# Routed experts: weights fetched in 16 KB and 8 KB runs per partition instead of 2 KB and 4 KB

### What is the reference?

```python
def expert_rows(args):                     # xb: rows of one expert, 1024 wide
    xb, e = args                           # w_e_gate, w_e_up: (32, 1024, 512); w_e_down: (32, 512, 1024)
    return (jax.nn.silu(xb @ w_e_gate[e]) * (xb @ w_e_up[e])) @ w_e_down[e]

ys = lax.map(expert_rows, (xs.reshape(n_groups_rows, EXPERT_ROWS, D), grp_e)).reshape(P, D)
contrib = ys[dest].astype(jnp.float32) * w_flat[order][:, None]
return jax.ops.segment_sum(contrib, tok_sorted, num_segments=T).astype(h.dtype)
```

### Which lines change?

The contraction index of gate and up is laid out so that partition p holds rows 8p to 8p+7, whole and next to each other: 8 x 512 values, 16 KB, in one run. Down is laid out as two runs of 8 KB: partition p holds rows 2p and 2p+1 of each half. So that products still meet the right rows, the gather reads every 8th feature of `h` as its stationary operand, and the hidden transpose reads every 2nd feature of `hh`. The bytes loaded, the number of loads and all matmul shapes stay.

```diff
-            gate = a["w_e_gate"][0].rearrange("e (c p) n -> e p c n", p=P)
-            up = a["w_e_up"][0].rearrange("e (c p) n -> e p c n", p=P)
-            down = a["w_e_down"][0].rearrange("e (c p) n -> e p c n", p=P)
+            gate = a["w_e_gate"][0].rearrange("e (p c) n -> e p (c n)", c=KC)
+            up = a["w_e_up"][0].rearrange("e (p c) n -> e p (c n)", c=KC)
+            down = a["w_e_down"][0].rearrange("e (n p j) d -> e p n (j d)", n=2, j=2)
 
             def expert(e, g, i=None):
-                for m, w in enumerate((gate, up, down)):
-                    load(slot(g + m, *((KC, 512) if m < 2 else (4, D))),
-                         w[bass.ds(e, 1)].rearrange("o p c n -> p (o c) n"), g + m, i, 3 * BODY)
+                for m, w in enumerate((gate, up)):
+                    load(ring[:, (g + m) % NS, :], w[bass.ds(e, 1)].rearrange("o p n -> p (o n)"), g + m, i, 3 * BODY)
+                load(ring[:, (g + 2) % NS, :].rearrange("p (n m) -> p n m", n=2),
+                     down[bass.ds(e, 1)].rearrange("o p n m -> p (o n) m"), g + 2, i, 3 * BODY)
...
+            by_feature = h[:, :, :].rearrange("p t (n k) -> p t n k", k=KC)
...
-                        last = pe.matmul(tpb[0][:, c * P:(c + 1) * P], h[:, t, k * P:(k + 1) * P], psel[:, b, t, :],
+                        last = pe.matmul(tpb[0][:, c * P:(c + 1) * P], by_feature[:, t, :, k], psel[:, b, t, :],
                                          start=(t == 0), stop=(t == TT - 1))
...
-                        last = pe.transpose(tpb[1][:, j * P:(j + 1) * P], hh[:, j * P:(j + 1) * P], ident[:, :])
+                        last = pe.transpose(tpb[1][:, j * P:(j + 1) * P],
+                                            hh.rearrange("p (n j) -> p j n", j=2)[:, j, :], ident[:, :])
```

### What did one profiled run look like?

How to read it: one execution, slowest core, us unless ns; L and a number is a source line. 1 busy time by engine, 2 the same in 40 slices (tenths; PEclk the granted TensorE clock), 3 DMA queues, 4 the chain that set the end, 5 groups by cost and what they waited for, 6 DMA issues and landing times.

```text
span 1697.8 us, 20319 instructions
## 1 busy us (share of the span) xinstructions
PE 1479.3 (87%) x8359; PEld 947.4 (56%) x8359; DVE 590.1 (35%) x962; ACT 320.6 (19%) x471; POOL 214.8 (13%) x322
## 2 busy tenths in 40 slices
PE   4899999687699999999999599678999796889996
PEld 1554323344455555555555244437999644489995
DVE  1235653523211111111111300626555416255554
ACT  1101000211000000000000101614333214143331
POOL 1000000002433242332330200010000110000000
PEclk7999999887899999999999799988999898989998
DMA  9889999434399999999999953105464541044620
GB/s 335 303 313 388 387 387 392 162 136 140 127 385 393 394 395 393 394 395 393 394 395 393 329 179 124 50 25 174 173 205 166 203 150 50 25 141 158 221 100 25
DMA packets 206067, 419.92 MB, mean 247 GB/s; under 512 B 5875, under 2 KB 51012, under 8 KB 205891
## 3 DMA queue, kind: packets, MB, share of 16 engines
q1 hardware_dynamic: 201442, 405.50, 65.4%
q0 software_dynamic: 4288, 12.70, 2.3%
q10 hardware_dynamic: 288, 1.05, 0.2%
HBM read 418.12 MB, written 1.11 MB: 247 GB/s over the span
## 4 chain that ended last, share of the span: by engine, by line
PE 68%; DMA 16%; DVE 7%; ACT 3%; issue 3%; SPq 3%; POOL 2%; DVEq 0%; POOLq 0%; ACTq 0%
PE bank L853 15%; PE bank L1218 15%; DMA ring<-in_w_e_up 10%; PE bank L1060 8%; PE bank L1234 7%; DMA ring<-in_w_in 5%; PE bank L1038 4%; PE bank L1096 3%; PE bank L844 3%; PE bank L1026 3%; PE bank L800 2%; PE bank L765 2%; SPq L406 1%; PE bank L823 1%; DMA hT<-in_qk_conv_b 1%
## 5 line engine op out<-in xcount | busy, mean ns | idle before, releaser
L853 PE MATMUL bank<-ring,hT 128*128 128x512 f32 x672 | 297.2, 603 | 7.5 <-DMA ring<-in_w_in 4.0
L1060 PE MATMUL bank<-ring,phase 128*64 128x256 f32 x2048 | 228.3, 379 | 11.3 <-DMA ring<-in_w_e_up 10.4
L853 PEld LDWEIGHTS bank<-ring,hT 128*128 128x128 f32 x672 | 129.1, 194 | 173.6 <-issue 160.7
L1218 PE MATMUL bank<-h_high,w_high_part 128*128 128x256 f32 x704 | 199.8, 284 | 13.9 <-DVE ring_low L2031 13.9
L1060 PEld LDWEIGHTS bank<-ring,phase 128*64 128x64 f32 x2048 | 146.6, 137 | 100.7 <-issue 17.1
L1218 PE MATMUL bank<-h_low,w_high_part 128*128 128x256 f32 x704 | 200.5, 285 | 0.0
L1218 PE MATMUL bank<-h_high,ring_low 128*128 128x256 f32 x704 | 199.5, 283 | 0.0
L2031 DVE TENSOR_TENSOR ring_low<-ring,w_high_part 128x2048 fp32r<-128x2048 f32 x66 | 150.9, 2291 | 88.3 <-ACT w_high_part L1488 76.5
L1218 PEld LDWEIGHTS bank<-h_high,w_high_part 128*128 128x128 f32 x704 | 134.2, 191 | 15.4 <-issue 14.7
L1218 PEld LDWEIGHTS bank<-h_low,w_high_part 128*128 128x128 f32 x704 | 136.6, 194 | 0.7
L1218 PEld LDWEIGHTS bank<-h_high,ring_low 128*128 128x128 f32 x704 | 133.8, 190 | 0.0
(11 more groups left out here) (316 smaller groups left out, 1639.9 us busy)
## 6 DMA issues: line engine op xcount, KB each, us to landing
ring<-in_w_e_gate SPq DMA_DIRECT2D x32, 2048.0 KB, 19.2
ring<-in_w_e_up SPq DMA_DIRECT2D x32, 2048.0 KB, 21.9
ring<-in_w_e_down SPq DMA_DIRECT2D x32, 2048.0 KB, 19.1
ring<-in_ada_w SPq DMA_DIRECT2D x24, 2048.0 KB, 19.0
ring<-in_f_w_in SPq DMA_DIRECT2D x44, 1024.0 KB, 7.0
ring<-in_w_ada SPq DMA_DIRECT2D x12, 2048.0 KB, 14.8
ring<-in_f_w_out SPq DMA_DIRECT2D x22, 1024.0 KB, 5.4
ring<-in_w_in SPq DMA_DIRECT2D x10, 2048.0 KB, 19.8
```

Of the source, the lines that this page charges most:

```text
L853: last = pe.matmul(o[:, :], lhs[:, k, t * P:(t + 1) * P], rhs[:, k, :], start=(k == 0), stop=(k == kc - 1))
L1060: last = pe.matmul(sc[0][64 * n:64 * n + 64, m * 256:(m + 1) * 256], xg[:, b, k, half_ * R:(half_ + 1) * R], s[:, k, n * 256:(n + 1) * 256 ...
L1218: last = pe.matmul(sc[m][:, u * S:(u + 1) * S], w[z][:, k, u, :], (hhi, hlo)[y][:, k, :], start=(k == 0 and z == y), stop=(k == KC - 1 and ...
```

### How long did it take before?

| | |
|---|---|
| median of 3 runs | 1698.79 us |
| span of the profiled execution, first to last instruction | 1697.8 us |
| mean granted TensorE clock, as a share of full speed | 0.941 |
| TensorE busy | 1479.3 us (87%) |
| DMA, all queues, over the span | 247 GB/s |
| DMA, 480 to 700 us | 394 GB/s, TensorE busy 213.31 of 220 us, clock 1.00 |
| DMA, 700 to 900 us | 394 GB/s, TensorE busy 185.45 of 200 us, clock 1.00 |
| first and last gate/up matmul starts | 450.2 and 938.8 us |
| one 2048 KB expert load, issue to landing, median | 19.2 (gate), 21.9 (up), 19.1 us (down) |

### What was predicted before the run?

The prediction took TensorE, then the loads of up, to pace the expert stage; faster loads would leave TensorE pacing it all. 1698.8 less 12.4 us of waits gave 1686.4, stated as 1687 us, range 1682 to 1714.

### Did it help?

The edit cost 3.4% of the run time.

The changed kernel takes 1756.74 us (median of 4 runs, 1753.67 to 1763.09), against 1700.4 us for the kernel before, run beside it. The ratio is 1.0335 with a 95% interval of 1.0307 to 1.0362: slower by about 56 us. The profiled execution has a span of 1751.9 us, 54.1 us more than the one of before (1697.8 us), at nearly the same mean granted clock (0.944 and 0.941).

A forecast was written before the change was run, and what follows sets the result against it.

The forecast's parts named there:

- Before, TensorE paces the first half of the stage and the loads the second, and the loads cost 12.4 us there: Expert stage: TensorE takes 15.1 us a block; later, load waits add 1.55 us a pair, 12.4 us over eight pairs.
- Runs of 16 and 8 KB come to 420 to 430 GB/s: Expert weight loads: longer runs raise the rate from 394 GB/s, giving 14.8 us a block, under TensorE's 15.1.
- Most of the lengthening of the strided weight loads stays hidden: Expert stage's gather: 16 weight loads a block at 32-byte stride, 192 ns each, lengthen slightly, mostly hidden; nothing charged.
- The rival, a doubled weight load with an end near 1741 us: Gather grows from 1.79 to 3.5 us, 55 us over 32 blocks less 12.4; chance of slower by over 0.5%: 0.25.
- The transposes' stride of 8 bytes costs nothing: Hidden transposes in the expert stage: two of them read at a stride of 8 bytes, and nothing was charged.

### Why was the prediction wrong?

The kernel became slower, 1756.74 us against 1700.4 us, where 1687 us and a gain were forecast. The main cause: the permuted contraction makes TensorE read the gather's stationary operand at a stride of 32 bytes. A weight load of 128 float32 columns then takes 335 instead of 192 ns, and the 16 matmul instructions of each block's gather 3.81 instead of 1.79 us. That stands on the path of TensorE, which already paced the first half of the stage and needed 15.1 of each block's 15.9 us in the second. With the strided reads alone (the gather's and the small one of the transposes), and the loads as they were, the kernel took 1757.43 us against 1698.47 us; with the long runs alone it took 1681.89 us. There the gather's weight loads lasted 192 ns under the same fast transfers, so contention between transfers and TensorE's reads isn't the cause.

Point by point:

- *Before, TensorE paces the first half of the stage and the loads the second, and the loads cost 12.4 us there.* Right. With long runs and contiguous reads no wait for a load is left, a pair of blocks takes 30.2 us, and the stage is 13.8 us shorter, the median of the kernel 16.6 us.
- *Runs of 16 and 8 KB come to 420 to 430 GB/s.* A little low for the rate of the transfers themselves: slices of 1.2 us show 437 GB/s most often where nothing stops them. In the mean of 480 to 900 us the long runs alone moved 416 GB/s, which is just what TensorE used up, 6.29 MB in 15.1 us. The Trainium skill, "DMA: Bandwidth & Descriptors", section "Where 436 GB/s comes from", gives 435.2 GB/s as what the 16 SBUF ports carry; the trace's 437 agrees with it. The same section has transfers between HBM and SBUF bound at about 358 GB/s, the HBM's rate divided by two cores; this kernel, on one core, ran them at 387 and 437, and the measurement decides.
- *Most of the lengthening of the strided weight loads stays hidden, so the sum has no term for them.* This is the step that failed. I took it as a sign of room that a load lasts 192 ns while the gather's matmul instructions follow each other every 112 ns. There was none: 143 ns more in each load became 126 ns more from one instruction to the next (3.81 us over 16 is 238 ns, against 112). The missing term is 32 blocks times 2.02 us, 64.6 us, and 1.3 us for the transposes (0.08 us a pair). With the 12.4 us of waits taken off, the sum would have been 53.5 us slower; the two profiled executions differ by 54.1 us. In the stage itself, 55.0 us longer, a lower granted clock in its first block (0.83 against 1.00) adds 2.0 us, another stretch below full clock (0.79 over 580 to 588 us) 0.7 us, and the shorter pause ahead of the last scatter takes 1.3 us off.
- *The rival, a doubled weight load with an end near 1741 us.* Its mechanism is what happened; slower by over 0.5% had been given a chance of 0.25. The load grew to 1.74 times and not to double, the distance between the gather's instructions to 2.1 times. A gather was priced at 3.5 us and measured at 3.8, which over 32 blocks is some 10 of the 16 us between 1741 and 1756.7.
- *The transposes' stride of 8 bytes costs nothing.* Nearly: their weight load went from 141 to 196 ns, but they are few, and the chain shows 0.08 us more a pair, 1.3 us in all.

Why the stride costs so much is narrowed by the size of the step. With long runs throughout, strides of 8, 16 and 32 bytes gave the gather weight loads of 196, 330 and 335 ns, and 192 ns without a stride. The step falls between 8 and 16 bytes, where the read goes from two float32 values in each 16 bytes to one. The Trainium skill, "Advanced Engine Details and Errata", section "SBUF Cachelines", says that SBUF is read in lines of 16 bytes and that at least two hits on a line are needed to hide its latency; the gather's four durations agree. The transposes fit less well: at 8 bytes, with two values used of each 16 bytes, their loads still went from 141 to 196 ns. The Trainium skill's page "SBUF — State Buffer", section "Door 1: The DMA port swizzle", adds that float32 may be strided by 4 values for free; here that stride, 16 bytes, cost 138 ns on a load of 192 ns, and the measurement decides. That lines are the mechanism is the word of these pages of the Trainium skill; the runs show the step and where it lies.

What stays open: how a kernel does that keeps the long runs and reads contiguously with the right rows, by writing the activation in permuted order once. It wasn't tried; 1681.9 us is what the long runs took with nothing paid for the permutation, in a kernel whose products pair the wrong rows.

### What carries over to other kernels?

When a layout change moves a permutation from the DMA to an engine's operand, cost that operand first: look for how many bytes lie between neighbouring elements (here the step came between 8 and 16), and whether the instruction stands on the path. A saving of waits is bounded by the wait itself (here 12.4 us), while a cost inside a repeated block is paid in every repetition (here 2 us, 32 times). Here the weight loads (192 ns) were longer than the distance between the matmul instructions that use them (112 ns), and hardly anything of a longer load was hidden; so overlap that a trace shows is not room for more of it.

### What did the runs show of the hardware that was not expected?

The gather's stationary float32 operand of 128 columns loads in 192 ns when contiguous, 196 ns at a stride of 8 bytes, 330 ns at 16 and 335 ns at 32: a step, not a slope. At 8 bytes the loads of the transposes of the hidden features take 196 ns too, but theirs were 141 ns when contiguous (before, then after):

```profile
L1078 PEld LDWEIGHTS bank<-ident,phase x32: 137/141/144, 611.5 to 844.5; 128*128 128x128 f32 x32
L1081 PEld LDWEIGHTS bank<-ident,phase x28: 196/196/218, 613.9 to 838.4; 128*128 128x128 f32 x28
```

Why the same shape starts from 141 ns there and from 192 ns in the gather isn't settled by these runs, so neither is what a stride of 8 bytes costs in general. TensorE's other work did not feel the DMA: at full clock the gate and up matmuls of a block took 6.91 to 6.93 us both with the loads at 394 GB/s and with slices of 437 GB/s.
